# Low parts of 13 weight chunks: computed on GpSimd instead of VectorE

**Trace summary.** The page is one execution under the profiler, slowest core; times in us unless marked ns, Lnnn a source line. Parts: engine busy times, 40 slices in busy tenths (PEclk is TensorE's granted clock), DMA queues, the critical chain, the costliest instruction groups (busy, mean ns, idle before and its releaser), DMA issues.

```text
span 552.5 us, 8467 instructions; the slowest of 8 cores (539.9 to 552.5 us)
## 1 busy us (share of the span) xinstructions
PE 504.4 (91%) x3138; PEld 451.3 (82%) x3138; DVE 395.3 (72%) x709; ACT 303.9 (55%) x552; POOL 67.0 (12%) x90
## 2 busy tenths in 40 slices
PE   3799679889999999999998987969999999999994
PEld 3797667878899888998898976848988889988893
DVE  3775997899975234476678855677878777788774
ACT  7767547954664334344547544555655655555552
POOL 0015970000302100023011010020000000000000
PEclk9899796997999999999999997996999999999998
DMA  7553242321142000300062497744566666666642
GB/s 175 201 191 114 77 130 76 115 77 40 40 139 78 0 1 24 129 2 0 3 227 87 135 224 196 213 148 146 195 214 206 217 203 206 214 202 216 211 130 62
DMA packets 22472, 72.69 MB, mean 132 GB/s; under 512 B 3759, under 2 KB 4023, under 8 KB 22432
## 3 DMA queue, kind: packets, MB, share of 16 engines
q1 hardware_dynamic: 21568, 69.17, 40.0%
q0 software_dynamic: 864, 2.99, 2.1%
HBM read 71.29 MB, written 0.86 MB: 131 GB/s over the span
## 4 chain that ended last, share of the span: by engine, by line
PE 68%; DVE 10%; DMA 7%; ACT 5%; POOL 5%; issue 3%; SPq 0%; DVEq 0%; POOLq 0%; ACTq 0%
PE ps L210 16%; PE ps L202 12%; PE ps L204 12%; PE ps L203 12%; PE ps L211 8%; DMA w_raw<-in_weights 5%; DVE w_lo L1161 3%; DMA x_in_t<-in_x_t 3%; ACT w_hi L720 2%; PE ps L1898 2%; PE ps L1909 2%; PE ps L1911 1%; PE ps L1889 1%; PE ps L1998 1%; PE ps L1890 1%
## 5 line engine op out<-in xcount | busy, mean ns | idle before, releaser
L1161 DVE TENSOR_TENSOR w_lo<-w_raw,w_hi 128x1024 fp32r<-128x1024 f32 (+3 forms) x125 | 148.6, 1191 | 61.6 <-ACT w_hi L720 61.3
L210 PE MATMUL ps<-h,w_hi 128*128 128x416 f32 x512 | 161.7, 375 | 5.9 <-issue 2.6
L720 ACT ACTIVATE w_hi<-w_raw 128x1024 fp32r<-128x1024 f32 (+3 forms) x125 | 127.4, 1022 | 50.3 <-DMA w_raw<-in_weights 34.8
L211 PE MATMUL ps<-h,w_lo 128*128 128x208 f32 x512 | 134.2, 262 | 0.0
L210 PEld LDWEIGHTS ps<-h,w_hi 128*128 128x128 f32 x512 | 98.8, 193 | 10.5 <-issue 5.0
L211 PEld LDWEIGHTS ps<-h,w_lo 128*128 128x128 f32 x512 | 100.2, 196 | 1.4
L202 PE MATMUL ps<-w_hi,h 128*128 128x512 f32 (+3 forms) x208 | 75.0, 361 | 11.5 <-DVE w_lo L1161 8.4
L204 PE MATMUL ps<-w_lo,h 128*128 128x512 f32 (+3 forms) x208 | 74.0, 356 | 0.0
L203 PE MATMUL ps<-w_hi,h 128*128 128x512 f32 (+3 forms) x208 | 73.9, 355 | 0.0
L202 PEld LDWEIGHTS ps<-w_hi,h 128*128 128x128 f32 (+1 forms) x208 | 41.1, 198 | 17.3 <-issue 9.2
L204 PEld LDWEIGHTS ps<-w_lo,h 128*128 128x128 f32 (+1 forms) x208 | 41.0, 197 | 5.4
(11 more groups left out here) (261 smaller groups left out, 995.4 us busy)
## 6 DMA issues: line engine op xcount, KB each, us to landing
w_raw<-in_weights SPq DMA_DIRECT2D x114, 512.0 KB, 4.4
x_in_t<-in_x_t SPq DMA_DIRECT2D x7, 512.0 KB, 7.0
w_raw<-in_weights SPq DMA_DIRECT2D x8, 256.0 KB, 4.1
negA<-negA_scratch POOLq DMA_DIRECT2D x1, 832.0 KB, 5.1
x_own<-in_x_rows POOLq DMA_DIRECT2D x1, 832.0 KB, 11.8
out_y<-y_n SPq DMA_DIRECT2D x4, 208.0 KB
w_raw<-in_weights SPq DMA_DIRECT2D x2, 408.0 KB, 9.4
x_in_t<-in_x_t SPq DMA_DIRECT2D x2, 256.0 KB, 4.1
```

Source lines behind the costliest of these rows:

```text
L210: pe.matmul(out, w_hi, x, start=first, stop=False, skip_group_check=True)
L211: return pe.matmul(out[:, 0, :], w_lo, x[:, 0, :], start=False, stop=last, skip_group_check=True)
L720: act.activation(w_hi[:, c % RING, 0:width(c)], raw[:, c % RAW, 0:width(c)], ACT.Copy).then_inc(w_hi_done, 1)
L1161: dve.tensor_tensor(w_lo[:, c % RING, 0:n], raw[:, c % RAW, 0:n], w_hi[:, c % RING, 0:n].bitcast(F32), ALU.subtract).then_inc(w_split, 1)
```

**Starting point.**

- time, median of 3 runs: 554.82 us (554.14 to 555.34)
- time of the profiled execution: 554.28 us
- its span on the slowest core (core 6): 552.5 us, the others 539.9 to 549.5 us
- busy, share of the span: TensorE 91%, VectorE 72%, ScalarE 55%, GpSimd 12%
- 86 to 172 us: busy of 86 us: TensorE 79.10, VectorE 74.32, ScalarE 54.25, GpSimd 5.67
- last of the 13 low parts on VectorE: starts at 170.78 us, 1.21 us

**Computes.**

```python
def block_layer(x, norm_mix_pre, w_in, ...):
    h = rmsnorm(x, norm_mix_pre)
    z = h @ w_in
    ...
    aq, ak, av, mq, mk, mv, mo, gate_pre, ga, gm = jnp.split(z, idx, axis=-1)
    a_out = axial_gqa(aq, ak, av, q_norm, k_norm) @ w_attn_o
    m_out = bidir_mlstm(mq, mk, mv, mo, gate_pre, b_if, mlstm_norm) @ w_mlstm_o
    merged = jax.nn.sigmoid(ga) * a_out + jax.nn.sigmoid(gm) * m_out
    x = x + rmsnorm(merged @ w_out, norm_mix_post)
    ...
```

**Patch.** The low parts of the chunks `mo` 0 to 3, `ga` 0 to 4 and `mkv` 0 to 3 (13 chunks) are computed by GpSimd, in the same order. Nine of them come in its program before the gating of `sig_o`, one between the two transfers of the gates' maxima, three after them. VectorE's program loses those passes, and at the end of the stage it waits for the count of `w_split` that the last of them brings.

```diff
@@ -156,6 +156,10 @@
     return chunk not in ENDS_WITH and (kind in ("tok", "out") or kind == "mkv" and i % 4 < 3)
 
 
+POOL_CHUNKS = range(CHUNK["mo", 0], CHUNK["mkv", 3] + 1)
+POOL_FIRST = POOL_CHUNKS.index(CHUNK["mkv", 0])
+
+
 def units_of(jobs):
 
     return [(JOB[x], kt) for x in jobs for kt in range(KD)]
@@ -642,6 +646,16 @@
                 rotate_odd(q_n[0:QT, part], q_turn[0:QT, :, :, part], q_odd[0:QT, :, part], q_r[0:QT, part, :, 0:1], q_odd_done)
 
 
+            def lower(c):
+
+                pool.wait_ge(w_hi_done, c + 1)
+                pool.tensor_tensor(w_lo[:, c % RING, :], raw[:, c % RAW, :], w_hi[:, c % RING, :].bitcast(F32),
+                                   ALU.subtract).then_inc(w_split, 1)
+
+            pool.wait_ge(w_split, POOL_CHUNKS[0])
+            for c in POOL_CHUNKS[:POOL_FIRST]:
+                lower(c)
+
             pool.wait_ge(late_in, 16 * 7)
             step.mark(pool.tensor_scalar(half_gain[:, :], m_gain[:, :], 0.5, None, ALU.mult))
             step.wait()
@@ -654,9 +668,12 @@
             pool.wait_ge(g_scans, 8)
             for d in range(2):
                 pool.dma_start(neg_scratch[d * MH:(d + 1) * MH, :], gf[32 * d:32 * d + MH, 0:OWN]).then_inc(neg_out, 16)
+            lower(POOL_CHUNKS[POOL_FIRST])
             pool.wait_ge(neg_out, 32)
             pool.dma_start(negA[:, :, :].rearrange("p r t -> p (r t)"),
                            neg_scratch.rearrange("r t -> (r t)").partition_broadcast(P)).then_inc(neg_in, 16)
+            for c in POOL_CHUNKS[POOL_FIRST + 1:]:
+                lower(c)
 
             pool.wait_ge(job_hi, hi_jobs(JOB["mk", 0, 0] + 1))
             pool.memset(v_ext[:, :, :, :, 2 * MD:2 * MD + 1].bitcast(F32), 1.0).then_inc(v_ones, 1)
@@ -1426,9 +1443,7 @@
                     dve.tensor_tensor(gs0[:, 0:OWN], gf[:, 0:OWN], gs1[:, 0:OWN], ALU.subtract).then_inc(g_scans, 1)
 
             least(0)
-            lower(CHUNK["mo", 0])
             least(1)
-            lower(CHUNK["mo", 1])
             for u in range(2 * NQ):
                 for j in attention_jobs(u - 1) if u else ():
                     keep_job(j)
@@ -1437,16 +1452,12 @@
                 keep_probs(u)
                 if u + 2 < 2 * NQ:
                     least(u + 2)
-                if u < 2:
-                    lower(CHUNK["mo", 2 + u])
-                for j in attention_jobs(u - 1) if u else ():
-                    lower(CHUNK[JOBS[j][:2]] + RING)
                 if 3 <= u < 11:
                     gate_scans(u - 3)
             combine(2 * NQ - 1)
             for j in attention_jobs(2 * NQ - 1):
                 keep_job(j)
-                lower(CHUNK[JOBS[j][:2]] + RING)
+            dve.wait_ge(w_split, POOL_CHUNKS[-1] + 1)
 
 
             def far_columns(p):
```

**Predicted.** VectorE was taken to limit the attention stage from 110 to 125 us. The terms -3.5 (passes), -1.5 (clock), +0.5 (last chunk) and +1 (engine interference) gave -3.5 us off 554.82, so 551.3 us, range 547.5 to 555.5.

**Effect.** Change in run time: +0.61%.

The kernel takes 556.29 us (median of 20 runs), and the kernel before, run beside it, 553.91 us. The ratio is 1.0061 with a 95% interval of 1.0042 to 1.0081: slower by about 3.4 us.

The account below looks back on a forecast made before the run.

Parts of the forecast that it names:

- VectorE is the limit of the middle of the stage: Attention stage, 110 to 125 us: VectorE busy 14.69 of 15 us, TensorE 11.98, so TensorE loses 3.0 us.
- The gain before any cost: Attention stage: 3.5 us saved by VectorE passes on the limiting path, plus 1.5 us of clock coming back.
- The clock's part: TensorE from 125 to 133 us, clock 0.57: of about 3.4 us lost there, 1.5 us was counted as regained.
- A pass on GpSimd takes 2.3 to 2.6 us: GpSimd's low parts: estimated 2.3 to 2.6 us for 1,024 elements a partition, hidden for chunks loaded ahead.
- The last chunk costs 0.3 to 0.6 us: Last chunk: GpSimd done at about 172.3 us where VectorE was done at 172.0, a loss of 0.3 to 0.6 us.
- The charge of 1 us for the two engines in each other's way: Scans and gate operations with two SBUF operands: one or two on the path wait beside GpSimd, 1 us in all.
- strongest way to the other side: Every scan waits up to 2.2 us for GpSimd, 4.4 to 6.6 us given back, about 557 us; slower by over 0.2%: 0.17.

**Why the prediction was wrong.**

The changed kernel was forecast to be faster by 3.5 us, at 551.3 us with a range of 547.5 to 555.5. It took 556.29 us, 0.61% more than the kernel before (0.42 to 0.81%), so the sign and the range both missed.

**The main cause.** Three of the 13 GpSimd passes (chunks `ga` 2, 3 and 4) meet a scan or gate operation of VectorE. With all passes at full length but these three made to begin after the scans, the kernel took 549.54 us, ratio 0.9957 (0.9922 to 0.9991) to the kernel before, where the changed kernel has 1.0061. With only these three at full length and the other ten cut to 8 columns it took 555.24 us, ratio 1.0038. With all 13 cut to 8 columns it took 549.27 us, ratio 0.9938. The meetings thus cost about 1% of the time, 5.5 to 6 us, and turn a gain of 2.4 us into the loss of 3.4.

**VectorE is the limit of the middle of the stage: right.** It was busy 14.69 of 15 us from 110 to 125 us while TensorE had gaps and then a low clock. With VectorE freed and GpSimd's passes cut to 8 columns, the kernel took 549.27 us, 0.6% under the kernel before.

**The gain before any cost, 3.5 us for passes on the path and 1.5 us of clock, 5 us: too large, though not by enough to turn the sign.** By their ratios the kernels without meetings gained 3.4 us (all passes cut to 8 columns, 1.8 to 5.1), 2.8 us (only the three cut, 1.3 to 4.3) and 2.4 us (none cut, the three held back, 0.5 to 4.3). The clock's part has the right sign and about the right size: the stage lost 5.4 us of clock a core before and 4.3, 3.0 and 2.9 us in these three. Where the gain comes from was told only in part: putting three of the 13 passes back on VectorE, each ahead of its scan, gave 554.03 us against 554.18, no gain that can be told. So the useful passes are those in the blocks with scans, as far as is known, since moving these three alone was not tried.

**A pass on GpSimd takes 2.3 to 2.6 us: right,** 2.37 us. The GPSIMD Engine Reference of the Trainium skill (Performance versus the Vector engine) has GpSimd 1.96 times slower than VectorE at an f32 addition of 2,048 elements; this trace agrees, with 2,369 against 1,215 ns, 1.95 times, at a subtraction of 1,024.

**The last chunk costs 0.3 to 0.6 us, 0.5 in the sum: right at its lower end.** From the last reciprocal of the stage to the first `mk_lo` it was 3.70 us before and 3.99 us after, so 0.29 us. The prediction's own figures give 0 to 0.3 us: 169.66 us and a pass of 2.3 to 2.6 us, against VectorE's 172.0.

**The charge of 1 us for the two engines in each other's way: this is the step that failed, with 5.5 to 6 us measured in its place.** It took one or two waits on the path. On every core three operations were hit, and the ten scan and gate operations grew from 12.6 to between 15.7 and 18.6 us: one scan from 2.28 to 3.01 or 4.25 us, one from 1.84 to between 3.5 and 3.8 us, and a scaling of 208 columns from 0.25 to between 0.74 and 2.35 us. The waits by themselves lengthen the stage by 2.3 us (82.9 against 80.6 us on cores with the same 3.4 us of lost clock). The clock made it more: TensorE, dry behind the held scan, ran at the 1.2 GHz level from 128 to 142 us on the slowest core, where the slowest core before had a low clock from about 125 to 133 us (0.57 over these 8 us), and two of the eight cores had stages of 91.4 us. The prediction had put 1.5 us of clock on the side of the gain; with the meetings, the clock lost in the stage grew instead, from 5.4 to 9.0 us a core. How much of the slowest cores' time is wait and how much is clock was not parted. That a delay of VectorE can be enough shows with the three passes back on VectorE, where nothing waited for GpSimd and stages still reached 89.5 us.

Chance was not at work in the meetings, and the trace before could have told it. In the block with the scan of 1,024 elements ScalarE finished the high part at 117.95 us, and a GpSimd pass of 2.4 us would have run until 120.3; VectorE, with its own pass of 1.2 us at 119.91 us taken away, would come to the scan at about 119.9 us, a wait of 0.4 us. The same working gives an estimated 2.0 us for the scan of 816 elements (high part at 131.35, VectorE free at 131.70 us) and 0.4 us for the scaling (141.66 and 143.6 us), nearly 3 us in all; measured were 3.2 to 6.0 us. The three meetings took place on all eight cores, in the profile of the changed kernel and in that of the kernel with only these three passes at full length. The prediction named this as its strongest way to the other side, with 4.4 to 6.6 us given back and about 557 us, but gave all slower outcomes a chance of 0.17.

The page SBUF — State Buffer of the Trainium skill (SBUF: two separate sides) calls the port pair that VectorE and GpSimd share an exclusive lock, "not a bandwidth split": a VectorE operation in a two-port mode, or one with two SBUF inputs beside a GpSimd operation that reads SBUF, takes it, and the later one waits for the whole instruction. This case agrees: the scan that began 0.26 us behind a pass of 2.37 us took 4.25 us where 2.28 us was its own time. VectorE's row minimum, which reads PSUM, was not lengthened beside the passes: over 1,024 elements it took 1.21 to 1.23 us before and after, also where a pass covered all of it.

**The slowest core.** Half the cores had a shorter stage than the typical one before (82.9 to 83.0 against 84.5 us). The mean stage grew by 1.8 us (84.0 to 85.8), the longest by 6.7 us (84.7 to 91.4), and the metric takes the slowest core. On the two cores with 91.4 us the clock had been low twice ahead of the scans, in the first 9 us of the stage and from about 24 us on; with the three passes held back, a core with just this history has a stage of 83.3 us. The fall from about 24 us on comes with the freed VectorE: no core before shows it, and some do in every kernel that moved the passes. Why one core with the same code has it and another not was not tried and stays open.

**What to carry to other kernels.**

Before you move an elementwise pass with SBUF operands to GpSimd, lay its expected start and its longer duration beside VectorE's timeline and look for scans and two-operand SBUF work in the same moments; here they met on all eight cores. The remedy can be one wait: a pass that is needed only later can start behind the scan, and here that alone was worth 5.5 to 6 us (ratio 0.9957 against 1.0061). And count the passes that lie where the limiting engine is full, not all that are moved: without the three beside the scans, the other ten of the 13 brought no gain that can be told.

**What the runs showed that was not expected.**

- A delay of 1 to 2 us on VectorE can be multiplied by TensorE's clock. Three passes of 1.2 us put back on VectorE ahead of the scans made stages 2.5 to 8.9 us longer than on cores with the same earlier clock where GpSimd made them behind the scans. On core 3 of the changed kernel the low level lasted from 128 to 142 us with TensorE's rows busy 14.00 of 14 us, behind 2.41 us busy of 4; with the scans free, 3.73 us of 4 at the same place, the clock stayed at 1.00.
- Moving work away can also lower the clock: with VectorE relieved, TensorE's busy time about 20 us into the stage went from 3.48 and 3.00 of 4 us to 4.00 and 2.6 to 2.8. The clock fell there on none of the eight cores before, and on four of eight cores of the kernel with GpSimd's passes cut to 8 columns, for a stage of 80.5 us on a core with this fall alone against 78.6 us on one without any.
- An operation of 0.25 us with a single SBUF source and an SBUF result (the scaling of the maxima) was held for up to 2.1 us as well, not only those with two SBUF operands.
